# One dot product in sixteen handed from VectorE to GpSimd and ScalarE, in seven of a layer's sixteen groups

## The edit

In groups 5, 6, 7, 12, 13, 14 and 15 of each layer the row with k = 2 is skipped in `dots`. GpSimd multiplies it in place by the normalised tokens, after it has issued the gather of row r + 4, and ScalarE copies the product over itself with a sum along the row into `pre`. The slot is then free by a semaphore of its own, for which GpSimd waits ahead of the gather of row r + 6. ScalarE's sums stand at fixed places of its order: those of groups 5 to 7 behind the last `keep_scores`.

```diff
--- before.py
+++ after.py
@@ -79,6 +79,7 @@
 SUMS = [r for r in range(ADDED[-1]) if r not in ADDED]
 SUMMED = len(SUMS)
 ADDED += range(ADDED[-1] + 1, V_ROWS)
+POOLED = [g * TOPK + k for g in (5, 6, 7, 12, 13, 14, 15) for k in (2,)]
 U_SLOT = [len(range(i, U_ROWS, URING)) for i in range(URING)]
 V_SLOT = [len(range(i, V_ROWS, VRING)) for i in range(VRING)]
 TILE_SLOT = [len(range(i, NKEYS, TILES)) + (EARLY // EARLY_RING if i < EARLY_RING else 0) for i in range(TILES)]
@@ -413,7 +414,9 @@
         vidx_ready = signal("vidx_ready", NB)
         u_loaded = [signal(f"u_loaded{i}", U_SLOT[i] * 16) for i in range(URING)]
         v_loaded = [signal(f"v_loaded{i}", V_SLOT[i] * 16) for i in range(VRING)]
-        u_free = signal("u_free", U_ROWS, start=URING)
+        u_free = signal("u_free", U_ROWS - len(POOLED), start=URING)
+        u_multiplied = signal("u_multiplied", len(POOLED))
+        u_summed = signal("u_summed", len(POOLED))
         v_free = signal("v_free", len(ADDED))
         v_summed = signal("v_summed", SUMMED)
         diag_ready = signal("diag_ready", SUMMED)
@@ -1329,7 +1332,16 @@
                     act.wait_ge(tops_ready.sem, tops_ready.upto(l, b + 1))
                     act.activation(tops[:, b, :], tops[:, b, :], ACT.Exp, scale=rstd[:, b:b + 1]).then_inc(gate_exped.sem, 1)
 
+                def sum_rows(g, k0, k1):
+
+                    for r in range(g * TOPK + k0, g * TOPK + k1):
+                        if r in POOLED:
+                            act.wait_ge(u_multiplied.sem, u_multiplied.upto(l, POOLED.index(r) + 1))
+                            b, u = r // PICKS, urow[r % URING]
+                            act.activation(u, u, ACT.Copy, accum_out=pre[:, b, r % PICKS:r % PICKS + 1]).then_inc(u_summed.sem, 1)
+
                 def gelu(b):
+                    act.drain()
                     act.wait_ge(dotted.sem, dotted.upto(l, b + 1))
                     act.activation(pre[:, b, :], pre[:, b, :], ACT.Gelu, scale=rstd[:, b:b + 1]).then_inc(gelued.sem, 1)
 
@@ -1388,7 +1400,11 @@
                     keep_scores(2 * i + 2)
                     take_query(2 * i + 3)
                 keep_scores(HEADS - 1)
+                sum_rows(5, 0, TOPK)
+                sum_rows(6, 0, TOPK)
+                sum_rows(7, 0, 8)
                 gate_exp(0)
+                sum_rows(7, 8, TOPK)
                 gelu(0)
                 keep_h(1)
                 take_picks(0)
@@ -1400,7 +1416,10 @@
                     if n < AHEAD:
                         diagonal(n)
                 evict(0, NHOT - 1)
+                for g in range(12, 15):
+                    sum_rows(g, 0, TOPK)
                 gate_exp(1)
+                sum_rows(15, 0, TOPK)
                 gelu(1)
                 take_picks(1)
                 diagonal(AHEAD)
@@ -1451,10 +1470,22 @@
                         pool.wait_ge(idx_ready.sem, idx_ready.upto(l, r // TOPK + 1))
                     elif r == TOPK // 2:
                         pool.wait_ge(idx_ready.sem, idx_ready.upto(l, 1))
-                    stop_until(pool, "pool", u_free.sem, u_free.upto(l, r - URING + 1))
+                    before = r - URING
+                    if before in POOLED:
+                        stop_until(pool, "pool", u_summed.sem, u_summed.upto(l, POOLED.index(before) + 1))
+                    else:
+                        stop_until(pool, "pool", u_free.sem, u_free.upto(l, len([i for i in range(before + 1) if i not in POOLED]) if before >= 0 else before + 1))
                     pool.indirect_dma_start(out=urow[r % URING], out_offset=None, in_=experts,
                                             in_offset=bass.IndirectOffsetOnAxis(ap=idx[:, b, k:k + 1], axis=0)
                                             ).then_inc(u_loaded[r % URING].sem, 16)
+                    if r - 4 in POOLED:
+                        multiply_row(r - 4)
+
+                def multiply_row(r):
+
+                    u = urow[r % URING]
+                    pool.wait_ge(u_loaded[r % URING].sem, u_loaded[r % URING].upto(l, 16 * (r // URING + 1)))
+                    pool.tensor_tensor(u, u, hn[:, r // PICKS, :], ALU.mult).then_inc(u_multiplied.sem, 1)
 
                 def spread_keys(g):
 
@@ -1493,6 +1524,9 @@
                             pool.wait_ge(query_done.sem, query_done.upto(l, QPIECES))
                         fetch_v(ahead)
                         ahead += 1
+                for r in range(U_ROWS, U_ROWS + 4):
+                    if r - 4 in POOLED:
+                        multiply_row(r - 4)
                 for r in range(ahead, V_ROWS):
                     fetch_v(r)
 
@@ -2102,6 +2136,8 @@
                     b = g // HEADS
                     for k in ks:
                         r = g * TOPK + k
+                        if r in POOLED:
+                            continue
                         u = urow[r % URING]
                         dve.wait_ge(u_loaded[r % URING].sem, u_loaded[r % URING].upto(l, 16 * (r // URING + 1)))
                         first = r % PICKS < 4
@@ -2148,6 +2184,7 @@
 
                 def finish_dots(b):
 
+                    dve.wait_ge(u_summed.sem, u_summed.upto(l, len([r for r in POOLED if r < (b + 1) * PICKS])))
                     dve.drain().then_inc(dotted.sem, 1)
                     dve.tensor_scalar(idx[:, b, :], pair_id, layer_base[:, 1:2], 2.0, ALU.add, ALU.mult)
                     dve.drain().then_inc(vidx_ready.sem, 1)
```

## What the kernel has to compute

```python
top_s, sel = lax.top_k(cand, PEER_TOPK)
idx = jnp.take_along_axis(cidx, sel, axis=-1)
gate = jax.nn.softmax(top_s, axis=-1)

def block(args):
    xb, ib, gb = args
    pre = jnp.einsum('td,thkd->thk', xb, expert_u[ib])
    act = jax.nn.gelu(pre.astype(jnp.float32), approximate=False) * gb
    return jnp.einsum('thk,thkd->td', act.astype(xb.dtype), expert_v[ib])
```

## Where the time went without the edit

| what | value |
|---|---|
| median of 3 runs (lowest, highest) | 3378.25 us (3377.93, 3379.71) |
| profiled execution: time, span | 3383.03 us, 3381.2 us |
| VectorE, GpSimd, ScalarE busy | 2646.6, 1229.1, 857.1 us |
| dots (line 2111), 496 of 512 rows of both layers | 1109.3 us, 2284 ns each |
| ScalarE passes over 128x2048 (line 1071) | 1854 ns each |
| gathers of rows (line 1455), 640 to 1200 us: issue to landing | 5.4 least, 9.4 median, 16.2 us most |

### One profiled run, no edit

One profiled execution on the slowest core, in us unless ns is written; L12 is line 12 of the kernel. 1 busy time (PEld: TensorE's weight loads), 2 busy tenths in 40 slices (PEclk: granted clock), 3 DMA queues, 4 the chain that ended last, 5 costly groups with the idle time before them and its releaser, 6 DMA issues.

```text
span 3381.2 us, 30476 instructions
## 1 busy us (share of the span) xinstructions
PE 2441.6 (72%) x10079; PEld 1663.5 (49%) x10079; DVE 2646.6 (78%) x3579; ACT 857.1 (25%) x1604; POOL 1229.1 (36%) x1058
## 2 busy tenths in 40 slices
PE   7999987702540099999989998976036401999998
PEld 7888876601330054444489787865013301544443
DVE  6776599998899985666667865999988999766665
ACT  5455400004780020000044554000057700200000
POOL 0000043334443335767500000433344433367775
PEclk9999998856765599999999999988567655999999
DMA  5445599999999979999945465999999999899998
GB/s 191 163 153 186 198 382 398 406 372 365 419 406 376 384 253 403 409 402 409 383 144 169 137 203 188 404 404 404 375 360 419 407 371 359 278 408 403 409 409 334
DMA packets 279678, 1119.50 MB, mean 331 GB/s; under 512 B 28696, under 2 KB 41184, under 8 KB 212960
## 3 DMA queue, kind: packets, MB, share of 16 engines
q0 software_dynamic: 147456, 805.37, 59.8%
q1 hardware_dynamic: 132064, 312.17, 25.6%
HBM read 1115.35 MB, written 2.10 MB: 330 GB/s over the span
## 4 chain that ended last, share of the span: by engine, by line
PE 50%; DVE 32%; DMA 8%; DVEq 4%; issue 4%; ACT 1%; POOL 1%; SPq 0%; POOLq 0%; ACTq 0%
PE PS L976 25%; DVE work L2111 24%; PE PS L600 18%; DMA work<-in_peer_u_dram,idx 6%; DVEq L1994 2%; PE PS L959 2%; PE PS L969 2%; DMA late<-in_peer_v_dram 1%; DVE gain L1995 1%; DVEq L2069 1%; DVE gain L1996 1%; DVE gain L2055 1%; DVE gain L1998 1%; DVE work L2068 1%; POOL work L1455 1%
## 5 line engine op out<-in xcount | busy, mean ns | idle before, releaser
L2111 DVE CUSTOM_DVE_ANT_0 work<-work,PS 128x2048 f32<-128x2048 f32 x496 | 1109.3, 2284 | 53.2 <-DMA work<-in_peer_u_dram,idx 38.7
L1455 POOL DMA_INDIRECT work<-in_peer_u_dram,idx x512 | 500.8, 978 | 1656.5 <-DVEq L2075 863.4
L1475 POOL DMA_INDIRECT late<-in_peer_v_dram,idx x344 | 460.7, 1339 | 269.6 <-DVEq L2179 128.5
L2178 DVE SCALAR_TENSOR_TENSOR xs<-late,pre,xs 128x1024 f32<-128x1024 f32 x296 | 380.4, 1285 | 226.4 <-DMA late<-in_peer_v_dram,idx 225.2
L946 PE MATMUL PS<-cst,pre 128*128 128x128 f32 x4 | 1.9, 475 | 565.5 <-DVEq L2159 565.5
L946 PEld LDWEIGHTS PS<-cst,pre 128*128 128x128 f32 x4 | 0.7, 182 | 566.7 <-DVEq L2159 566.7
L1475 POOL DMA_INDIRECT hn<-in_peer_v_dram,idx x168 | 229.3, 1365 | 136.2 <-issue 49.0
L600 PE MATMUL PS<-hi,hT_hi 128*128 128x512 f32 (+1 forms) x704 | 273.8, 389 | 2.3 <-DVE lo L1579 2.3
L600 PE MATMUL PS<-hi,hT_lo 128*128 128x512 f32 (+1 forms) x704 | 267.8, 380 | 0.0
L600 PE MATMUL PS<-lo,hT_hi 128*128 128x512 f32 (+1 forms) x704 | 267.6, 380 | 0.0
L976 PE MATMUL PS<-late 128*128 128x512 f32 x544 | 258.7, 599 | 6.4 <-DMA late<-in_peer_v_dram 6.4
(11 more groups left out here) (336 smaller groups left out, 4442.2 us busy)
## 6 DMA issues: line engine op xcount, KB each, us to landing
late<-in_peer_v_dram SPq DMA_DIRECT2D x144, 512.0 KB, 6.7
hn<-in_peer_v_dram SPq DMA_DIRECT2D x128, 512.0 KB, 6.7
raw<-in_w_in_dram SPq DMA_DIRECT2D x40, 1024.0 KB, 4.9
gain<-in_w_in_dram SPq DMA_DIRECT2D x38, 1024.0 KB, 4.9
raw<-in_w_out_dram SPq DMA_DIRECT2D x16, 1024.0 KB, 5.1
gain<-in_w_out_dram SPq DMA_DIRECT2D x16, 1024.0 KB, 5.2
work<-in_peer_query_dram SPq DMA_DIRECT2D x16, 512.0 KB, 7.2
query_raw<-in_peer_query_dram SPq DMA_DIRECT2D x8, 1024.0 KB, 10.7
```

The costliest lines, as they stand in the source:

```text
L1455: pool.indirect_dma_start(out=urow[r % URING], out_offset=None, in_=experts, in_offset=bass.IndirectOffsetOnAxis(ap=idx[:, b, k:k + 1], ax ...
L1475: pool.indirect_dma_start(out=vrow[r % VRING], out_offset=None, in_=halves_v, in_offset=bass.IndirectOffsetOnAxis(ap=idx[:, b, k:k + 1], a ...
L2111: dve.tensor_tensor_reduce(u, u, h, 1.0, 0.0, ALU.mult, ALU.add, pre[:, b, r % PICKS:r % PICKS + 1]).then_inc(u_free.sem, 1)
L2178: dve.scalar_tensor_tensor(out=x, in0=vrow[r % VRING], scalar=pre[:, b, k:k + 1], in1=x, op0=ALU.mult, op1=ALU.add)
```

## Timing with the edit

Change in run time: +0.26%.

The changed kernel took 3389.11 us (median of seven runs, 3385.63 to 3392.93) against 3379.71 us (3377.93 to 3386.6) for the kernel before: a ratio of 1.0026, 95% interval 1.0017 to 1.0036. It is slower by about 9 us, although 14 dots had left VectorE.

The account below looks back on a forecast made before the run. VectorE was taken to set the pace, busy 38.5 of 40 us, with gathers close behind. 31 us removed, less 13 for group 5 and 5 for new waits, saved 13 us: 3365 us, range 3350 to 3379.

Parts of the forecast that it names:

- 0.4 us of new waits in each of the 12 groups other than 5: Dots outside group 5: row rate nears the gathers' most, over 400 GB/s against 419, costing 5 us in all.
- Group 5 gives back 13 us: Sum behind head 7's scores frees the slot late; the dot of k = 8 waits 5 to 8 us per layer.
- Removed: 14 dots at 2.21 us, 31 us, all on the path: VectorE: 14 dots, following each other at 2.21 us, leave it, taking 31 us off the path.
- GpSimd's product takes 5.1 us: GpSimd, off the path: 128x2048 product estimated at four times the 1.27 us of a 128x512 one, 5.1 us.
- What follows the dots keeps their gain: After the dots: later work starts earlier and keeps the gain, 13 us in the forecast.
- The way to the other side: GpSimd's product holds back its gathers, 14 groups lose 3 us each, about 3395 us; slower by over 0.2% had chance 0.11.

## Review

### Why the prediction was wrong

It forecast 3365 us, a gain of 13 us; the kernel took 3389 and lost 9. The waits named below are idle time of VectorE ahead of its dots that ended when a gather landed, in the profiled executions, both layers together.

- **The step that failed: 0.4 us of new waits in each of the 12 groups other than 5, 5 us in all.** They were 18.0 us. By the time from choice to choice those groups lost 2 us together instead of gaining 22: groups 6 and 7 lost 1.8 and 0.3 us on average, 12 to 14 gained 1.1, 15 lost 2.0. The estimate set a group's mean rate, over 400 GB/s, against 419 and found room. But the mean contains the pauses in which VectorE chooses experts and the six slots that the gathers write to fill up. From one choice to the next VectorE takes a dozen dots almost without a pause, at 2.21 us, and 1.05 MB in 2.21 us is 474 GB/s. Rows come every 2.49 us once the filled slots are used up, 421 GB/s. The skipped dot stands in that run, so VectorE arrives at the next row before the row does.
- **Where the 18.0 us come from.** With the 14 dots skipped and their work given to nobody, the 12 groups already waited 8.9 us; with the transfers of the skipped rows cut to a sixteenth as well, 2.9 us, and the kernel went from 15 to 17 us of gain to 26. So 6 us by these waits, and 10 by the medians, came back because the rows could not arrive faster. With group 5 left to VectorE the 12 groups waited 12.2 us: some 6 of the 18.0 are the aftermath of group 5, whose late gathers leave fewer slots filled for group 6. The other 3 or so appear only with GpSimd's and ScalarE's work; which part of it causes them was not taken apart.
- **Put at nothing: VectorE's copy of 128x8 in group 15.** It lasted 4.18 us in each layer instead of 0.17, until GpSimd's product ended, 8 us in all. Moved ahead of the product it took 0.17 us again, but the kernel gained nothing (3393.59 us), and 4 us of new waits for rows came in that group. With the product cut to 128 columns, so that neither the copy nor the gathers behind the product were held, the kernel took 6 us less (3383.24 us).
- **Group 5 gives back 13 us.** Right, in mechanism and size: its dots waited 6.0 us in the first layer and 6.7 in the second, 12.7 in all, where 5 to 8 in each were forecast (the forecast's own times, slot free at 688.6, 5.4 us of gather, row wanted at 691, give 3 at the least). The product was ready at 673.6 us, but the sum stood in ScalarE's order behind the copy of head 7's scores, which comes only after VectorE has read those of head 6 in the same group. The next gather went out at 687.5 us, and the transfers fell to 178 GB/s for 16 us. With that sum alone moved ahead of the copy, the kernel took 3373.65 us, 15 us less; with group 5 left to VectorE, 3373.78.
- **Removed: 14 dots at 2.21 us, 31 us, all on the path.** They left VectorE, but not all of their time left the path: skipped for free they gained 15 to 17 us, and 20 us by the time of the dots in the profiled execution.
- **GpSimd's product takes 5.1 us.** It took 4.50 to 4.57. The Trainium skill, GPSIMD Engine Reference, section 3.1, gives 4497 ns for a `tensor_tensor` addition on 2048 float32; the trace agrees, for a multiplication.
- **What follows the dots keeps their gain.** It kept the loss: the dots of the two layers became 8 us longer by the trace, the kernel 9 by the medians.
- **The way to the other side** was named (gathers held back by GpSimd's product, so that each of the 14 groups loses 3 us instead of gaining 2.2, 3395 us). The measured 3389 us are near its time, but not for its reason: the length of the product was worth 6 us. Its sum does not fit its words either: 14 groups losing 3 us each would give about 3420 us, and 3395 comes out only if the 3 us stand against a gain of 2.2 in the same group.

The main cause of the measured outcome is thus this: the 31 us taken off VectorE came back as waits for rows, 12.7 us in group 5 through one late sum and 18.0 us in the other 12 groups, and 8 us more went into the held copy. That is 38.7 us against 31, and the dots became 8 us longer; the waits in all other groups fell by 2.5 us, so the sum closes to within 3 us. Only the 18.0 and the 8 were not forecast. The late sum alone decides the sign: with it moved, the kernel is 6 to 8 us faster than before (ratio 0.9983; 3373.65 us against 3381.71 for the kernel before on the same chip). Between that kernel and the free skip lie 9 us by the medians and 13 by the time of the dots. They are the held copy's 8 us and 6 us more of waits for rows, less the 2 us that the free skip spends on small copies.

### What to carry to other kernels

Compare a producer and a consumer inside the stretch where the consumer runs without pause, not by their means over a period: where rows arrive every 2.49 us and are used every 2.21, work taken off the consumer turns into waiting. When a slot's release moves to another engine, look up what stands ahead of it in that engine's order, since one sum that starts 11 us late stops every gather queued behind it. Work moved off the busiest engine costs something elsewhere, so a free skip of it (here 15 to 17 us of 31) is a cheap thing to measure first; the move itself, with its late sum put right, kept 6 to 8.

### What the runs showed of the hardware

- A copy of VectorE, 128x8 float32 within SBUF, took 4.18 us beside GpSimd's product in both layers, and 0.17 us without it. The dots, which read one operand from PSUM, kept 2.28 and 2.29 us beside such products. The Trainium skill, GPSIMD Engine Reference, section 8, says that GpSimd shares its SBUF interfaces with VectorE and that they contend where a VectorE instruction is in a two-port mode or has two SBUF inputs. The held copy has one SBUF input, so it fits the first case if it ran in such a mode; which mode it was in, and the second case, no run here shows.
- Gathers of 128 rows of 8 KB landed 2.49 us apart, by the starts of the dots that waited for them one after the other: 421 GB/s; from 674 to 690 us the kernel before showed 422 GB/s, with its DMA engines busy all the time (share 1.01).
